# Down-projection pieces inside the up phase of a two-layer decoder trunk, with per-channel scales on ScalarE and two-chunk operations on VectorE and GpSimd

**Profiler page.** One profiled execution on the slowest core, in us unless ns is written; L12 is line 12 of the kernel. 1 busy time (PEld: TensorE's weight loads), 2 busy tenths in 40 slices (PEclk: granted clock), 3 DMA queues, 4 the chain that ended last, 5 costly groups with the idle time before them and its releaser, 6 DMA issues.

```text
span 3458.7 us, 50513 instructions; the slowest of 8 cores (3432.8 to 3458.7 us)
## 1 busy us (share of the span) xinstructions
PE 2806.4 (81%) x14844; PEld 1336.8 (39%) x14844; DVE 2493.9 (72%) x3997; ACT 1705.2 (49%) x2583; POOL 1217.0 (35%) x937
## 2 busy tenths in 40 slices
PE   2658872998989899898786788468988989889886
PEld 1324461443434344343333446323433434334332
DVE  1547735878888897886756675378879888897773
ACT  2336513655546465554435663245655556555552
POOL 2447613134233333432235763123324232332312
PEclk9788855999999999999997997579999999999998
DMA  9896273667677576765723114624545556454542
GB/s 184 132 159 137 61 179 109 166 158 206 175 183 198 160 205 153 202 171 150 206 79 133 65 48 109 190 76 128 183 131 170 153 156 185 137 166 140 153 152 91
DMA packets 173642, 513.72 MB, mean 149 GB/s; under 512 B 18032, under 2 KB 45808, under 8 KB 170352
## 3 DMA queue, kind: packets, MB, share of 16 engines
q1 hardware_dynamic: 160736, 438.87, 41.7%
q0 software_dynamic: 12640, 71.62, 13.7%
HBM read 525.41 MB, written 91.37 MB: 178 GB/s over the span
## 4 chain that ended last, share of the span: by engine, by line
PE 43%; DVE 23%; issue 11%; DMA 8%; ACT 7%; POOL 5%; another core or an unknown queue 2%; SPq 1%; DVEq 0%; ACTq 0%; POOLq 0%
PE P L551 18%; PE P L581 9%; PE P L524 6%; DVE R L1111 5%; PE P L455 4%; DVE R L1114 3%; DMA R<-mod_c 3%; DVE R L940 2%; DVE R L862 2%; PE P L433 2%; DMA R<-up_b 1%; DVE R L1059 1%; DMA R<-taps_b 1%; ACT L625 1%
## 5 line engine op out<-in xcount | busy, mean ns | idle before, releaser
L551 PE MATMUL P<-R 128*128 128x512 bf16 x5632 | 1283.1, 382 | 128.9 <-DVE ZT L1118 95.0
L551 PEld LDWEIGHTS P<-R 128*128 128x128 bf16 x5632 | 541.2, 98 | 820.0 <-issue 205.9
L757 ACT ACTIVATE R<-P,PV 128x512 f32<-128x512 f32 x704 | 537.7, 775 | 487.2 <-PE P L551 465.7
L581 PE MATMUL P<-R 128*128 128x512 bf16 x2816 | 643.8, 391 | 35.5 <-DVE ZT L1118 19.1
L1111 DVE SCALAR_TENSOR_TENSOR R<-P,PV,R 128x511 f32<-128x511 f32 x704 | 523.5, 744 | 119.3 <-ACT R L757 113.8
L1114 DVE SCALAR_TENSOR_TENSOR R<-P,PV,R 128x510 f32<-128x510 f32 x704 | 527.1, 749 | 75.0 <-DVE R L1111 2.3
L581 PEld LDWEIGHTS P<-R 128*128 128x128 bf16 x2816 | 281.8, 100 | 392.4 <-issue 84.4
L1263 POOL TENSOR_TENSOR R<-X,R 128x512 f32<-128x512 f32 x128 | 168.2, 1318 | 515.9 <-DVE R L932 515.9
L1270 POOL TENSOR_TENSOR X<-X,R 128x512 f32<-128x512 f32 x128 | 167.0, 1308 | 432.0 <-DVE R L940 369.7
L1212 POOL TENSOR_TENSOR SQ<-SQ 128x512 f32<-128x512 f32 x144 | 185.7, 1290 | 326.8 <-ACT SQ L617 186.5
L617 ACT ACTIVATE SQ<-X 128x1024 f32<-128x1024 f32 x128 | 134.6, 1054 | 264.5 <-POOL X L1270 145.1
(11 more groups left out here) (141 smaller groups left out, 3227.6 us busy)
## 6 DMA issues: line engine op xcount, KB each, us to landing
R<-up_b SPq DMA_DIRECT2D x352, 512.0 KB, 4.1
R<-down_b SPq DMA_DIRECT2D x256, 352.0 KB, 3.0
X<-x_fm SPq DMA_DIRECT2D x64, 512.0 KB, 9.6
X<-xs_s SPq DMA_DIRECT2D x64, 512.0 KB, 5.7
up_b<-up_c POOLq DMA_DIRECT2D x22, 1024.0 KB, 13.7
xs_s<-R SPq DMA_DIRECT2D x32, 512.0 KB, 7.1
out_fm<-R SPq DMA_DIRECT2D x32, 512.0 KB, 5.5
R<-mod_c POOLq DMA_DIRECT2D x12, 1024.0 KB, 22.2
```

Of the source, the lines that this page charges most:

```text
L551: mm = pe.matmul(P[:, 2 * (j % 2) + g, :], lhsT=WU[s][:, kc, g * 128:(g + 1) * 128], rhs=HTF[:, kc, :], start=kc == 0, stop=kc == 7)
L581: mm = pe.matmul(P[:, 2 * pair + m % 2, :], lhsT=WD[s][:, kc, :], rhs=AT[:, 11 * half + kc, :], start=half == 0 and kc == 0, stop=half == ...
L757: act.activation(out=ACC[:, n % 3, g, :], in_=P[:, 2 * (j % 2) + g, :], func=AF.Identity, scale=PV[:, l, PV_FW + 88 + jj:PV_FW + 89 + jj], ...
```

**Old kernel.**

| | before |
|---|---|
| time, median of 3 (lowest, highest) | 3454.84 us (3450.87, 3466.36) |
| the profiled execution: span of its slowest core | 3458.7 us |
| spans of the 8 cores | 3432.8 to 3458.7 us |
| TensorE busy (matmuls) | 2806.4 us, 81% |
| VectorE busy | 2493.9 us, 72% |
| ScalarE busy | 1705.2 us, 49% |
| GpSimd busy | 1217.0 us, 35% |
| mean granted TensorE clock of the slowest core | 0.910 |

**Task.**

```python
D_MODEL, BATCH, SEQ, DEPTH = 1024, 8, 4096, 2      # D_FF = 2816 = 22 * 128
for l in range(DEPTH):
    mod = silu(c) @ mod_w[l] + mod_b[l]
    sh1, sc1, g1, sh2, sc2, g2 = split(mod, 6)

    h = rms_norm(x, mix_pre_g[l]) * (1.0 + sc1) + sh1
    z = h @ w_in[l]
    ...                        # branches A (gated unit), B (conv, layer norm, silu), C (pooling)
    y = concatenate([rms_norm(y_a, ga), rms_norm(y_b, gb), rms_norm(y_c, gc)])
    y = y @ w_out[l]
    x = x + g1 * rms_norm(y, mix_post_g[l])

    h = rms_norm(x, ffn_pre_g[l]) * (1.0 + sc2) + sh2
    u = causal_depthwise_conv(h @ ffn_up[l], ffn_conv_w[l], ffn_conv_b[l])   # 3 taps
    ug, uv = split(u, 2)
    y = (gelu(ug) * uv) @ ffn_down[l]
    x = x + g2 * rms_norm(y, ffn_post_g[l])
```

**Change tried.** The down weights are stored as one block for each output chunk and loaded in pieces of 8, 8 and 6 matmuls (24 loads of a tile in place of 16, four buffers in place of three). Four pieces, the first two pieces of output chunks 0 and 1, are done in the up phase after steps 14, 16, 19 and 20, in banks 4 and 5, which the output projection has left by then. The third pieces of chunks 0 and 1 and the first piece of chunk 2 stand in an order in which the matmuls on the last two products come late. TensorE's transposes of the next tile now wait for the eviction of all eight down chunks of the tile before. The modulation columns go to a bank of their own kind (`SF`) and three of their steps move (1, 5, 9 to 3, 6, 9).

The gain times modulation factor of both post norms (`DV`) is applied by ScalarE as it evicts, so that VectorE multiplies two chunks by the norm in one `tensor_tensor`, and GpSimd adds two chunks at a time. ScalarE also applies scale and shift of the FFN input (`ffn_pre`), and subtracts and scales in the layer norm (`ln_center`, `ln_out`); GpSimd multiplies the layer norm's output by the branch gain (`branch_row`). `layer_norm` is cut in two, and its statistics come ahead of `ffn_pre` on VectorE. The pair sums of squares on GpSimd become one 2-chunk and one 1-chunk addition.

```diff
 MG = 8 // max(1, NT // 2)
 MQ = 48 // NT
-MQJ = [1 + q * 20 // (MQ - 1) for q in range(MQ)]
+MQJ = [3, 6, 9, 13, 17, 21]
 OUTJ = [2, 3, 4, 6, 7, 8, 10, 11]
 POSTJ = 12
 YMJ = 13
+KP = ((0, 8), (8, 16), (16, 22))
+DNSEQ = [(0, 0), (1, 0), (0, 1), (1, 1), (0, 2), (1, 2)] + [(m, p) for m in range(2, 8) for p in range(3)]
+ND = len(DNSEQ)
+DNPOS = {mp: n for n, mp in enumerate(DNSEQ)}
+EARLYJ = {14: 0, 16: 1, 19: 2, 20: 3}
+DNBANK = [4, 5, 0, 1, 2, 3, 4, 5]
 
 DIV = {"pre": D_MODEL, "post": D_MODEL, "fpre": D_MODEL, "fpost": D_MODEL, "C": 256, "A": 384}
...
+    def dn_done(i, m):
+        return p_dn, ND * i + DNPOS[(m, 2)] + 1
...
-            def mod_quarter(q):
-                out = bank(("mq", q))
+            def mod_quarter(l, t, q):
+                if q > 0:
+                    pe.wait_ge(v_mq, q)
+                if q % MQ == 0:
+                    i = l * NT + t
+                    last = ("fpost", i - 1) if t > 0 else ("A", i + NT - 1)
+                    pe.wait_ge(a_ln, ST[last] + 1)
                 pe.wait_ge(d_msq, 16 * (q + 1))
                 for kc in range(8):
-                    mm = pe.matmul(out[:, 0:1], lhsT=MSQ[:, kc, :], rhs=SCb[:, kc:kc + 1], start=kc == 0, stop=kc == 7)
-                mm.then_inc(p_ring, 1)
+                    mm = pe.matmul(SF[:, 0:1], lhsT=MSQ[:, kc, :], rhs=SCb[:, kc:kc + 1], start=kc == 0, stop=kc == 7)
+                mm.then_inc(p_mq, 1)
+
+            def piece(i, m, p, k0=None, k1=None):
+                a, b = KP[p]
+                k0, k1 = (a, b) if k0 is None else (k0, k1)
+                s, n = wd_load(i, DNPOS[(m, p)])
+                pe.wait_ge(l_wd[s], n)
+                for kc in range(k0, k1):
+                    if m < 3:
+                        pe.wait_ge(v_at, NJ * i + kc + 1)
+                    mm = pe.matmul(P[:, DNBANK[m], :], lhsT=WD[s][:, kc - a, :], rhs=AT[:, kc, :], start=kc == 0, stop=kc == NJ - 1)
+                if k1 == b:
+                    mm.then_inc(p_dn, 1)
...
                     else:
-                        pe.wait_ge(a_yf, 8 * (i - 1) + 2 * (2 + j) + 2)
+                        pe.wait_ge(a_yf, 8 * (i - 1) + 2 * j + 4)
...
                     if j == 0 and more:
+                        if t > 0:
+                            pe.wait_ge(a_yf, 8 * i)
...
                     if l + 1 < L:
                         for q in range(MQ):
                             if MQJ[q] == j:
-                                mod_quarter(t * MQ + q)
-                for m in range(8):
-                    pair = (NJ + m // 2) % 2
-                    if m < 4 and m % 2 == 0:
-                        pe.wait_ge(v_zt, NJ * i + NJ - 1 + m // 2)
-                    elif m % 2 == 0:
-                        pe.wait_ge(a_yf, 8 * i + m - 2)
-                    for half in range(2):
-                        s, n = wd_load(i, 2 * m + half)
-                        pe.wait_ge(l_wd[s], n)
-                        for kc in range(11):
-                            if m == 0:
-                                pe.wait_ge(v_at, NJ * i + 11 * half + kc + 1)
-                            mm = pe.matmul(P[:, 2 * pair + m % 2, :], lhsT=WD[s][:, kc, :], rhs=AT[:, 11 * half + kc, :],
-                                           start=half == 0 and kc == 0, stop=half == 1 and kc == 10)
-                        mm.then_inc(p_dn, 1)
-                    if m == 0:
-                        if more:
-                            stat("fpre", i + 1)
-                        elif l + 1 < L:
-                            stat("pre", i + 1)
+                                mod_quarter(l, t, t * MQ + q)
+                    if j in EARLYJ:
+                        if EARLYJ[j] == 0:
+                            for key in (("out", i + 1, 7), ("out", i + 1, 6)) if more else ():
+                                pe.wait_ge(*freed(key))
+                            if t > 0:
+                                pe.wait_ge(a_yf, 8 * i)
+                        piece(i, *DNSEQ[EARLYJ[j]])
+                piece(i, 0, 2, 16, 21)
+                piece(i, 1, 2, 16, 21)
+                pe.wait_ge(v_zt, NJ * i + NJ - 1)
+                piece(i, 2, 0, 0, 7)
+                piece(i, 0, 2, 21, 22)
+                piece(i, 1, 2, 21, 22)
+                piece(i, 2, 0, 7, 8)
+                if more:
+                    stat("fpre", i + 1)
+                elif l + 1 < L:
+                    stat("pre", i + 1)
+                for m, p in DNSEQ[DNPOS[(2, 1)]:]:
+                    if p == 0 and m == 4:
+                        pe.wait_ge(v_zt, NJ * i + NJ)
+                    if p == 0 and m in (6, 7):
+                        pe.wait_ge(a_yf, 8 * i + m - 5)
+                    piece(i, m, p)
...
-                    act.wait_ge(g_xa, 8 * i)
-                act.activation(out=YM[:, m, :], in_=out_bank(key), func=AF.Copy).then_inc(fb[RING[key][0]], 1)
+                    act.wait_ge(g_xa, 4 * i)
+                act.activation(out=YM[:, m, :], in_=out_bank(key), func=AF.Identity, scale=DV[:, i // NT, 8 + m:9 + m]).then_inc(fb[RING[key][0]], 1)
...
+            def ln_center(i):
+                act.wait_ge(v_lb, i + 1)
+                act.wait_ge(g_pow, 2 * i + 1)
+                for b in range(4):
+                    act.activation(out=YB[:, b, :], in_=YB[:, b, :], func=AF.Identity, scale=LS[:, 1, b:b + 1], bias=LB[:, b:b + 1]).then_inc(a_xh, 1)
+
+            def ln_out(i):
+                act.wait_ge(g_row, i + 1)
+                if i % NT > 0:
+                    act.wait_ge(*ready(("tr", i - 1, 2)))
+                for b in range(4):
+                    yb = act.activation(out=YBb[:, b, :], in_=YB[:, b, :], func=AF.Identity, scale=LS[:, 3, b:b + 1])
+                yb.then_inc(a_ybb, 1)
...
+            def ffn_pre(i, q):
+                l = i // NT
+                act.wait_ge(v_fxr, 4 * i + q + 1)
+                if q == 0:
+                    if i % NT == 0:
+                        act.wait_ge(*ready(("pl", i + NT - 1, 1)))
+                    else:
+                        act.wait_ge(p_up, 2 * NJ * i)
+                for c in (2 * q, 2 * q + 1):
+                    act.activation(out=HTF[:, c, :], in_=ACC[:, q % 3, c % 2, :], func=AF.Identity, scale=DV[:, l, 16 + c:17 + c],
+                                   bias=MOD[:, l, 24 + c:25 + c]).then_inc(a_htf, 1)
...
-                    act.activation(out=YF[:, m, :], in_=bank, func=AF.Copy).then_inc(a_yf, 1)
+                    act.activation(out=YF[:, m, :], in_=bank, func=AF.Identity, scale=DV[:, l, 24 + m:25 + m]).then_inc(a_yf, 1)
                     if m == 0:
                         if more:
                             rstd("fpre", i + 1)
                         elif l + 1 < L:
                             rstd("pre", i + 1)
-                    if m == 4 and t + 2 < NT:
-                        ln_tanh(i + 2)
-                    if m == 5 and t + 2 < NT:
-                        ln_squares(i + 2)
+                    if m in (1, 2) and more:
+                        ffn_pre(i + 1, 2 * m - 2)
+                        ffn_pre(i + 1, 2 * m - 1)
+                    if t + 2 < NT:
+                        if m == 2:
+                            ln_center(i + 2)
+                        if m == 3:
+                            ln_tanh(i + 2)
+                        if m == 4:
+                            ln_squares(i + 2)
+                        if m == 6:
+                            ln_out(i + 2)
...
             def post_f(i, m):
-                l = i // NT
                 n = ST[("fpost", i)]
                 if m == 0:
                     v.wait_ge(a_rs, n + 1)
-                v.scalar_tensor_tensor(out=YF[:, m, :], in0=YF[:, m, :], scalar=DV[:, l, 24 + m:25 + m], in1=SS[:, n % 3, :],
-                                       op0=ALU.mult, op1=ALU.mult).then_inc(v_yf, 1)
+                v.tensor_tensor(out=YF[:, 2 * m:2 * m + 2, :], in0=YF[:, 2 * m:2 * m + 2, :],
...
                 v.wait_ge(g_pow, 2 * i + 1)
-                for b in range(4):
-                    n = step(v.tensor_scalar(out=YB[:, b, :], in0=YB[:, b, :], scalar1=MV[:, b, 0:1], scalar2=LS[:, 1, b:b + 1],
-                                             op0=ALU.subtract, op1=ALU.mult))
+                v.scalar_tensor_tensor(out=LB[:], in0=MV[:, :, 0], scalar=-1.0, in1=LS[:, 1, :], op0=ALU.mult, op1=ALU.mult).then_inc(v_lb, 1)
                 v.wait_ge(d_cb, 16 * (2 * l + 2))
                 v.wait_ge(d_rw, 16 * (l + 1))
-                v.wait_ge(v_self, n)
+                v.wait_ge(a_xh, 4 * i + 4)
...
-                v.wait_ge(g_pow, 2 * i + 2)
-                if t > 0:
-                    v.wait_ge(*ready(("tr", i - 1, 2)))
-                for b in range(4):
-                    ins = v.scalar_tensor_tensor(out=YBb[:, b, :], in0=YB[:, b, :], scalar=LS[:, 3, b:b + 1], in1=ROWS[:, 2, :],
-                                                 op0=ALU.mult, op1=ALU.mult)
-                ins.then_inc(v_ybb, 1)
...
```

(122 more changed lines are left out.)

85 lines of the change are left out of this document (44 added, 41 removed).

**Forecast.** TensorE was to bound the tile once its waits were filled. Gains of 70 us (layer 1), 10 us (clock) and 40 us (layer 0) sum to 120 of 3454.84 us: 3335 us predicted, range 3290 to 3400.

**Effect.** New time over old: 1.0044, so close to no change.

| | before | after |
|---|---|---|
| median of all executions | 3489.47 us (14) | 3482.7 us (14) |
| lowest | 3450.87 us | 3470.21 us |
| ratio after to before | | 1.0044, 95% interval 1.0023 to 1.0064 |
| profiled execution, slowest core | 3458.7 us | 3468.7 us |
| mean granted TensorE clock of that core | 0.910 | 0.898 |

The change made nothing faster: it is 0.2 to 0.6% slower, where 3335 us was forecast.

What follows compares the result with a forecast made beforehand.

Steps and rivals of the forecast that it cites:

- Some 70 of the 81.6 us of waits in layer 1: Layer 1's FFN phase: about 70 us back from TensorE's 81.6 us of waits on the bank-releasing copy and the gated product.
- TensorE was then to bound the tile: ConvFFN tile of layer 1: with down pieces filling TensorE's waits and VectorE's work shortened, TensorE should set the tile's time.
- VectorE was to save about 4 us a tile with two-chunk operations: ConvFFN phase: each pair of 872 ns scalings on VectorE becomes one two-chunk operation, estimated to save about 4 us a tile.
- Some 10 us were to come from a clock that falls less often: TensorE's clock was to fall less often after waits, giving some 10 us.
- In layer 0 the waits for transfers were to stay, and 40 us to come back: Layer 0: modulation-weight (44.0 us) and up-weight (19.8 us) waits stay; the copy costs 36.1 us; 40 us counted back.
- The strongest way to slower: ScalarE's last down evictions behind GpSimd-delayed layer-norm output stall TensorE's transposes about 10 us in 14 tiles: about 3475 us.

**Why the prediction was wrong.**

The main cause, in two parts. First, the early down pieces are worth nothing: without them the changed kernel took 1.0036 of the time before, with them 1.0044. In the two stretches compared, TensorE's waits in the up phase on VectorE's bank-releasing copy went from 88.7 us to 17.1 us with them (99.7 us in the changed kernel without them). But they made 72.5 us of waits on the last products of the gated multiply at the head of the down phase, most of it in layer 0, where 29.0 us had been, all in layer 1; without the pieces there are none. The second last of these products is there some 6 us after the last up matmul. Before, 20 matmuls of the first output chunk, 4.3 us, lay ready for that time, and the pieces took 16 of them away.

Second, fewer matmuls stand behind the statistics of the FFN norm. From these statistics a serial chain over ScalarE, VectorE and GpSimd (FFN input, layer norm) leads to the next tile's transposes. The change made it shorter, 35.5 us in place of 38.4, but TensorE's down matmuls behind the statistics went from 154 to 124, which is 6.5 us of work. So TensorE came to the transposes and stood, 52.2 us in the two stretches where it had been 9.7. Without the early pieces, which leaves 124 matmuls there too, it was 52.0 us. With the two statistics matmuls placed 15 matmuls, some 5 us, earlier and ScalarE's rsqrt ahead of its first down eviction, the wait fell to 14.0 us and the kernel to 0.9879 of the time before (interval 0.9773 to 0.9985); with the transposes and the layer norm's output placed later, to 0.9887 (0.9830 to 0.9944).

The two new waits took up 86.0 of the 109.8 us that the waits on the copy in the up phase and on modulation weights gave back, and GpSimd's later sums before the statistics took another 16.1 us. The small loss has another place: the stretch between the two FFN phases takes 496.5 to 499.3 us on the eight cores where it took 481.6 to 487.5 us. The prediction has no term for it.

Point by point:

- Some 70 of the 81.6 us of waits in layer 1 were to come back. This step failed. The waits named did shrink in the up phase (52.6 to 13.4 us), but the 29.0 us at the head of the down phase became 32.1, and 26.4 us at the transposes and 8.5 us before statistics came in; all listed waits there went from 86.0 to 81.0 us. The prediction took a sum of waits as work that can be moved into them, and did not ask what had covered the latency where the moved work had stood.
- TensorE was then to bound the tile. It does not: of a tile of 146.80 us it is busy 134.99, part of that at the lower clock. Two latencies hold it up, the last products' and that of the chain behind the statistics.
- VectorE was to save about 4 us a tile with two-chunk operations. Mis-sized. The busy time per tile fell by 9.3 us in all, but in the up steps, the only place where VectorE was the one waited for, a step of 4.59 us became one of 4.49 (taken without early pieces, since with them VectorE is hardly waited for): one two-chunk operation of 1.14 us from start to the next start replaced two of 0.67. For the eight pairs of a tile that is 1.6 us, an estimate from these times.
- Some 10 us were to come from a clock that falls less often. Of the wrong sign. The new waits are longer (in layer 1 1.5 and 3.8 us at the head and up to 4.7 at the transposes; before, 2.7 and 1.3 us at the head and elsewhere mostly 0.97), and matmuls behind them run at a mean clock of 0.61 to 0.68. The core's mean went from 0.910 to 0.898, and the same 14844 matmuls were busy 2833.7 us and not 2806.4, 27.3 us more. Of these 13.6 us lie in the two FFN phases, where the new waits are; 11.2 us lie before the first, where there are none of them. The Trainium skill has the mechanism in "TensorE: Matmul & The Clock Gate" (HAM oscillation — how this bites in real kernels): after a long wait TensorE is throttled again and its next burst starts at the lower clock. The trace agrees, with 16 matmuls in 5.86 us after a wait of 3.77 us and in 3.61 us elsewhere.
- In layer 0 the waits for transfers were to stay, and 40 us to come back. Half wrong. Those for up weights stayed (19.8 and 19.3 us). Those for modulation weights did not: 44.0 to 5.8 us, an unexpected 38 us. Two of the six steps that use these weights had moved (1 to 3, 5 to 6), and their results go to a bank of their own; no run took this alone, so its cause is open. The 38 us too were used up, by 40.4 us on the last products and 25.8 us at the transposes.
- The strongest way to slower was to be the last down eviction, held up on ScalarE behind a layer-norm output that waits for GpSimd, ahead of the transposes, at 10 us a tile. The mechanism is the one that occurred, with 4.1 to 4.7 us in 12 tiles and not 10 us in 14. The time named for this case, 3475 us, is the one measured (3470.2 to 3487.5 us), but by luck: it set 140 us against a gain of 120 us that was not there. The profile before already had the end of the layer norm 4.2 to 5.0 us behind the start of the next tile in layer 0 and in every second tile of layer 1 (0.8 us in the others); the prediction took 30 matmuls out from in front of it and did not read it as a bound.

The Trainium skill, in "Perfetto Trace Analysis" (Optimization Strategy), advises to find the gaps on the engine to be kept full and to make what they depend on "start sooner, or complete faster". The runs agree: 32 matmuls moved into the gaps gave nothing, and starting the statistics 5 us sooner gave some 40 us (3.0 us a tile of layer 1 and 3.5 us a tile of layer 0).

What stays open: the kernel without early pieces is still about 0.4% slower than before. In every variant of the changed kernel the stretch between the FFN phases takes 495 to 508 us where it took 482 to 488 us, about as much as is missing, and most of it comes up in the eight tiles of the mixer's input side. Whether that is GpSimd's pair sums, which now wait for both pairs of squares, or ScalarE's order was not separated. With the matmuls on the last three products, the transposes and the layer norm's output all placed later, the kernel took 3413.9 to 3418.6 us, still some 80 us above the 3335 us that were forecast; in layer 0 TensorE then waits 72.8 us for weights. What this order would give with more weight buffers was not tried.

**What to carry to other kernels.**

Before moving work into an engine's gaps, ask what wait that work hides where it stands; the last step's latency through the other engines has to be covered by something, and an in-order queue should do the matmuls that need nothing new first. Where a tile's end is a serial chain over several engines, measure the chain from its first release to its last use, compare it with the work that the waiting engine has behind that release, and shorten the chain or start it sooner. Here the chain got 3 us shorter and the work behind its start 6.5 us, and the engine stood; two matmuls moved by 5 us were worth some 40 us, and 32 matmuls moved out of the phase nothing. Reordering across buffers needs a look at when each buffer is released, or the wait comes back as a DMA's.

**What the runs showed of the hardware.**

Here VectorE and GpSimd held each other up when operations with two inputs from SBUF overlapped. The multiply and the addition of the layer norm have the same shape (128 x 1536, f32) on VectorE: the multiply takes 1.758 us each time. The addition took 1.758 us before in all 16 cases. After the change it took that in the two cases in which GpSimd did nothing beside it, and 3.71 to 3.72 us in the other 14, where GpSimd's two-chunk addition, 2.35 us in the median and 3.44 us here, runs beside it in the timeline above. This adds 1.96 us to the chain. The shapes and times, from the instructions of each line (min/median/max ns), first of the changed kernel, then of the one before:

```profile
L1127 DVE TENSOR_TENSOR R<-R,ROWS x16: 1758/3717/3723, 513.4 to 3149.0; 128x1536 f32<-128x1536 f32 x16
...
L1125 DVE TENSOR_TENSOR R<-R,ROWS x16: 1757/1758/1760, 511.6 to 3147.1; 128x1536 f32<-128x1536 f32 x16
...
L1049 DVE TENSOR_TENSOR R<-R,ROWS x16: 1757/1758/1759, 524.2 to 3139.6; 128x1536 f32<-128x1536 f32 x16
```

The times fit engines that take turns by whole instructions. VectorE's multiply began first and kept its 1.76 us; GpSimd's addition, begun 1.24 us before the multiply's end, took 1.09 us more than elsewhere. VectorE's addition, begun 2.10 us before the end of GpSimd's, took 1.96 us more. GpSimd's next one, begun 1.48 us before the end of VectorE's, took 2.60 us where the median is 1.28.

The Trainium skill states such contention in "GPSIMD Engine Reference" (Key points): GpSimd shares its SBUF interfaces with VectorE and contends with instructions of two SBUF inputs. The trace agrees, with 3.717 for 1.758 us.

Two chunks in one GpSimd addition cost nearly as much as two additions (2.35 us for 1024 columns, 1.28 us for 512), but the result of both comes at the end. Behind the last squares the pair sum is now 2.35 us and the final one 1.27 us or more, where one 512-column addition and the final one had stood, and TensorE waits 1.4 us before each such statistics matmul where it had waited 0.33 us (18.4 us and 2.3 us in the two stretches). This was read from the traces and not tried by itself.
